# Delta-rule heads: 16-row diagonal blocks of the triangular inverse solved on VectorE instead of three block levels on TensorE

### Which function is being tuned?

```python
dn_qkv = silu(short_conv(dn_qkv, conv_w))          # 4 taps
dq, dk, dvv = split(dn_qkv)                        # 16 heads of 128
dq = l2norm(dq) * 128 ** -0.5; dk = l2norm(dk)
# per head and chunk of tokens (gated_delta_rule):
gam   = cumsum(g)
decay = where(i >= j, exp(gam[i] - gam[j]), 0)
kb    = kc * beta
lmat  = where(i > j, (kb @ kc.T) * decay, 0)
rhs   = concatenate([vc * beta, kb * exp(gam)])
sol   = triangular_solve(lmat, rhs, unit_diagonal=True)   # (I + L)^-1 rhs
qk    = (qc @ kc.T) * decay
# then a scan over the chunks with a 128x128 state
```

### Which lines change?

The inverse's diagonal blocks of 16 rows (levels 0 to 3 of the doubling) are no longer built level by level. VectorE masks and packs the strictly lower entries of the 32 blocks of a head, spreads them with one transposition, and solves row after row, 15 rows of a product and a sum each, with the growing solution (`solved`) in PSUM bank 6. The result is written to `XT`, TensorE transposes it, ScalarE copies it to `X`, and levels 4, 5 and 6 go on as before, all three now within unit 2 (`UPDATES` is 3; a level's name in the code, `lv`, is the one before it). The decay factors of a head are computed at the end of its fourth unit and no longer in the first unit of the next; the output of a head is written one unit later into the next head; the turns are dealt out differently over the units. The core of the diff (semaphore counts, buffer places and the SyncE loop are left out):

```diff
+SOLVED = 16
+FIRST_LEVEL = 3
+UPDATES = LEVELS - 1 - FIRST_LEVEL
...
+        solved = bank[6][:, 0:P].rearrange("p (c n) -> p c n", c=4)
+        egc = bank[6][:, T - 4:T]
...
-            return range(*((0, 2), (2, 5), (5, 8), (8, 10))[j] if n == MANY else (2 * j, 2 * j + 2))
+            return range(*((0, 1), (1, 4), (4, 7), (7, 10))[j] if n == MANY else ((0, 1), (1, 3), (3, 5), (5, 8))[j])
...
                     pe.wait_ge(bank_free[0], h * 2 + (B_DN // 2 + 2))
+                    pe.wait_ge(d_bb, h + 1)
                     for c in range(4):
                         mm = nc.tensor.transpose(bank4[6][:, c, :], cc(dv[p], c), ident)
                     mm.then_inc(d_p1, 1)
-                if j == 0 and k == 12:
-                    pe.wait_ge(d_b0, h + 1)
+                if j == 1 and k == 11:
+                    pe.wait_ge(d_x, h * (UPDATES + 1) + 1)
+                    pe.wait_ge(d_kv, h + 1)
                     for c in range(4):
-                        mm = nc.tensor.transpose(bank4[3][:, c, :], cc(bt[0], c), ident)
-                    mm.then_inc(d_b0t, 1)
-                if j in (1, 2) and k in (0, 6, 11):
-                    lv = 3 * (j - 1) + (0, 6, 11).index(k)
+                        mm = nc.tensor.transpose(bank4[5][:, c, :], cc(XT, c), ident)
+                    mm.then_inc(d_xt, 1)
+                if j == 2 and k in (1, 6, 11):
+                    lv = FIRST_LEVEL + (1, 6, 11).index(k)
+                    if lv == FIRST_LEVEL:
+                        pe.wait_ge(d_xc, h + 1)
...
-                    if 0 < lv < LEVELS - 1:
+                    if lv > FIRST_LEVEL:
                         for c in range(4):
                             mm = nc.tensor.transpose(bank4[6][:, c, :], cc(X, c), ident)
                     mm.then_inc(d_t1, 1)
-                if j in (1, 2) and k in (2, 8, 13):
-                    lv = 3 * (j - 1) + (2, 8, 13).index(k)
+                if j == 2 and k in (3, 8, 13):
+                    lv = FIRST_LEVEL + (3, 8, 13).index(k)
...
+            def decay_factors(h):
+
+                dve.wait_ge(d_egc, h + 1)
+                step(v.scalar_tensor_tensor(nbeg[:, :], bcol[:, :], -1.0, egc, ALU.mult, ALU.mult))
+                dve.wait_ge(d_dec, h + 1)
+                step(v.tensor_copy(masked[:, :, P // SOLVED, :], unit_rows[:, :].unsqueeze(1).to_broadcast([P, 4, SOLVED])))
+                v.tensor_tensor(bt[0][:, :], dec[:, :], BB[:, :], ALU.mult).then_inc(d_bb, 1)
+
+            def solve_blocks(h):
+
+                dve.wait_ge(d_p1, h * 4 + 1)
+                dve.wait_ge(d_bb, h + 1)
+                step(v.tensor_tensor(bank[4][:, :], bank[4][:, :], bt[0][:, :], ALU.mult))
+                step.sync()
+                step(v.tensor_tensor(masked[:, :, 0:P // SOLVED, :].rearrange("p c g s -> p c (g s)"), bank4[4],
+                                     b4(minus[:, :]), ALU.mult))
+                dve.wait_ge(d_kv, h + 1)
+                step(v.tensor_copy(solved, one32[:, :].unsqueeze(1).to_broadcast([P, 4, 32])))
+                step.sync()
+                step(v.tensor_reduce(packed_l[:, :, :], masked[:, :, :, :].rearrange("p c g s -> p c s g"), AX.X, ALU.add))
+                step.sync()
+                step(v.transpose(known[:, :, :], packed_l[:, :, :].rearrange("p c s -> p (c s)").unsqueeze(2)
+                                 .to_broadcast([P, 4 * SOLVED, 32])))
+                step.sync()
+                of_row = known[:, :, :].rearrange("p (c s) (g j) -> p c s g j", c=4, j=SOLVED)
+                x = solved.rearrange("p c (g s) -> p c g s", s=SOLVED)
+                for i in range(1, SOLVED):
+                    step(v.tensor_tensor(terms[:, :, :, 0:i + 1], of_row[:, :, i, :, 0:i + 1], x[:, :, :, 0:i + 1], ALU.mult))
+                    step.sync()
+                    step(v.tensor_reduce(x[:, :, :, i], terms[:, :, :, 0:i + 1], AX.X, ALU.add))
+                    step.sync()
+                v.tensor_tensor(XT[:, :].rearrange("p (c a n) -> p c a n", c=4, a=4),
+                                solved.unsqueeze(2).to_broadcast([P, 4, 4, 32]),
+                                inside[:, :].rearrange("p (a n) -> p a n", a=4).unsqueeze(1).to_broadcast([P, 4, 4, 32]),
+                                ALU.mult).then_inc(d_x, 1)
+
+            def query_decays(h):
+
+                dve.wait_ge(d_p1, h * 4 + 2)
+                step(v.tensor_tensor(qks[:, :], bank[3][:, :], dec[:, :], ALU.mult))
+
+            def later_levels(h, p):
+
+                dve.wait_ge(d_eg, h + 1)
+                v.tensor_tensor(qd[:, :], dq[p][:, :], eg[:, :], ALU.mult).then_inc(d_in, 1)
+                for lv in (FIRST_LEVEL, FIRST_LEVEL + 1):
+                    v.tensor_tensor(r4(bt[(lv + 1) % 2]), bank4[4], level(lv + 1), ALU.mult).then_inc(d_bt, 1)
...
                     if not first:
+                        if j == 0:
+                            solve_blocks(h - 1)
                         delta_part(h - 1, 1 - p, j, turns_between(units, j), next_turn)
-                        next_turn()
+                        if j:
+                            next_turn()
...
                         ins.then_inc(d_cv, 1)
                         if not first:
+                            if j == 0:
+                                query_decays(h - 1)
                             ahead_of_unit(h - 1, j)
...
+                        if j == 0 and not first:
+                            if not (isinstance(h, int) and h == 1):
+                                output(h - 2, p)
+                            later_levels(h - 1, 1 - p)
                     else:
-                        if not first:
+                        decay_terms(h)
+                        while queue:
                             next_turn()
                         dve.wait_ge(d_th, h * 4 + j + 1)
                         v.scalar_tensor_tensor(dz[p][:, :], th[:, :], 1.0, bank[1][:, :], ALU.add, ALU.mult
                                                ).then_inc(bank_free[1], 1)
-                        if not first:
-                            dve.wait_ge(bank_free[1], use)
-                            output(h - 1, 1 - p)
+                        decay_factors(h)
```

More of the change, by code:

```diff
@@ L79 @@
 MANY, FEW = 5, 4
-MANY_HEADS = 10
-C_MANY = TURN_A + TURN_G + TURN_0
-C_FEW = C_MANY + MANY * MANY_HEADS
+MANY_PAIRS, FEW_PAIRS = 5, 2
+C_ONE = TURN_A + TURN_G + TURN_0
+C_MANY = C_ONE + FEW
+C_FEW = C_MANY + 2 * MANY * MANY_PAIRS
 DBUF = 3
@@ L229, in hybrid_block @@
         dq, dk, dv, dz = zip(*[[dn(f"{x}{p}") for x in "qkvz"] for p in range(2)])
-        (cv, th, dsq, drs, BG, BB, eg, dec, qks, bt0, bt1, X, XT, T1, kdec, vb, qd) = [
-            dn(x) for x in ("cv", "th", "sq", "rs", "BG", "BB", "eg", "dec", "qks", "bt0", "bt1",
-                            "X", "XT", "T1", "kdec", "vb", "qd")]
-        bt = [bt0, bt1]
+        cv, th, dsq, drs, BG, BB, eg = [dn(x) for x in ("cv", "th", "sq", "rs", "BG", "BB", "eg")]
+        at_known = spots[0]
+        bt1, X, T1 = [dn(x) for x in ("bt1", "X", "T1")]
+        spots.pop(0)
+        XT, qks, bt0, kdec, vb, qd = [dn(x) for x in ("XT", "qks", "bt0", "kdec", "vb", "qd")]
+        dec = place("dn_dec", [P, T], F32, r1 + 2 * T * 4)
+        bt = [bt0, bt1]
+        known = place("dn_known", [P, 4 * SOLVED, 32], F32, at_known)
+        masked = place("dn_masked", [P, 4, P // SOLVED + 1, SOLVED], F32, at_known + 4 * T * 4 - 4 * (P + SOLVED) * 4)
+        solved = bank[6][:, 0:P].rearrange("p (c n) -> p c n", c=4)
+        egc = bank[6][:, T - 4:T]
+        terms = place("dn_terms", [P, 4, 32 // SOLVED, SOLVED], F32, r1 + 3 * T * 4 + 512)
+        packed_l = place("dn_packed", [P, 4, SOLVED], F32, r1 + 3 * T * 4 + 1024)
+        unit_rows = place("dn_unit_rows", [P, SOLVED], F32, r1 + 3 * T * 4 + 1280)
+        one32 = place("dn_one32", [P, 32], F32, r1 + 3 * T * 4 + 1344)
+        minus = place("dn_minus", [P, P], F32, r1 + 3 * T * 4 + 1472)
+        inside = place("dn_inside", [P, P], F32, offset["acst"] + 4 * T * 4)
         small = spots.pop(0)
@@ L238, in hybrid_block @@
         kcol = place("dn_kcol", [P, 4], F32, small + 128)
-        egc = place("dn_egc", [P, 4], F32, small + 160)
         nbeg = place("dn_nbeg", [P, 4], F32, small + 192)
@@ L330, in hybrid_block @@
         (d_th, d_cv, d_nrm, d_bc, d_dd, d_kc, d_eg, d_dec, d_egc, d_p1, d_bt, d_x, d_kv,
-         d_in, d_t1, d_t1c, d_xx, d_ks, d_r, d_v, d_vc, d_st, d_s, d_o, d_done, d_b0, d_b0t) = (
+         d_in, d_t1, d_t1c, d_xx, d_ks, d_r, d_v, d_vc, d_st, d_s, d_o, d_done, d_bb, d_xt, d_xc) = (
             sem("d_" + n) for n in (
                 "th", "cv", "nrm", "bc", "dd", "kc", "eg", "dec", "egc", "p1", "bt", "x",
-                "kv", "in", "t1", "t1c", "xx", "ks", "r", "v", "vc", "st", "s", "o", "done", "b0", "b0t"))
+                "kv", "in", "t1", "t1c", "xx", "ks", "r", "v", "vc", "st", "s", "o", "done", "bb", "xt", "xc"))
         s_oh, s_ol, s_back, s_mrg, s_mh, s_ml, s_x2, s_x2d = (
```

(119 more changed lines are left out.)

12 lines of the change are left out of this document (6 added, 6 removed).

### Where does the old version spend its time?

The page is one execution under the profiler, slowest core; times in us unless marked ns, Lnnn a source line. Parts: engine busy times, 40 slices in busy tenths (PEclk is TensorE's granted clock), DMA queues, the critical chain, the costliest instruction groups (busy, mean ns, idle before and its releaser), DMA issues.

```text
span 4826.9 us, 66035 instructions
## 1 busy us (share of the span) xinstructions
PE 4642.5 (96%) x24602; PEld 4186.0 (87%) x24602; DVE 2780.6 (58%) x4289; ACT 1655.7 (34%) x2209; POOL 2414.5 (50%) x1220
## 2 busy tenths in 40 slices
PE   3899999999999999999989999999999999999998
PEld 2788887788888888878859999999999999999997
DVE  7343422555555554254555688777772666666664
ACT  2322221444444444222233333322323333333333
POOL 2333333322232222333434688877775767767663
PEclk7999999999999999999999999999999999999999
DMA  9487778878777666567645566599996888888883
GB/s 368 159 269 251 252 237 286 286 252 257 250 249 251 221 221 200 210 246 242 258 153 196 185 200 207 177 325 356 355 354 239 292 307 323 302 315 311 308 322 124
DMA packets 370464, 1244.73 MB, mean 258 GB/s; under 512 B 47712, under 2 KB 113376, under 8 KB 313088
## 3 DMA queue, kind: packets, MB, share of 16 engines
q1 hardware_dynamic: 242576, 834.77, 51.2%
q0 software_dynamic: 49152, 268.67, 14.8%
q10 hardware_dynamic: 78576, 139.36, 8.3%
HBM read 1039.48 MB, written 201.59 MB: 257 GB/s over the span
## 4 chain that ended last, share of the span: by engine, by line
PE 53%; issue 35%; POOL 8%; DMA 1%; DVE 1%; ACT 1%; POOLq 0%; ACTq 0%; SPq 0%; DVEq 0%
PE bank L1047 7%; PE bank L1051 7%; PE bank L1049 7%; PE bank L1134 7%; PE bank L1136 7%; PE bank L1135 7%; POOL lo L641 7%; PE bank L730 3%; PE bank L732 3%; PE bank L734 3%; POOL lo L651 1%; PE bank L744 1%; POOL G_d L689 1%; DMA half<-ada_late 0%; DMA cf<-act_d 0%
## 5 line engine op out<-in xcount | busy, mean ns | idle before, releaser
L641 POOL TENSOR_TENSOR lo<-raw,hi 128x2048 fp32r<-128x2048 f32 x168 | 772.4, 4598 | 1632.6 <-ACT hi L1193 1632.6
L651 POOL TENSOR_TENSOR lo<-raw,hi 128x1024 fp32r<-128x1024 f32 x376 | 905.0, 2415 | 453.2 <-ACT hi L1510 449.4
L730 PE MATMUL bank<-xh,hi 128*128 128x512 f32 x2336 | 980.1, 420 | 17.4 <-POOL lo L641 9.7
L734 PE MATMUL bank<-xh,lo 128*128 128x512 f32 x2336 | 918.0, 393 | 0.0
L732 PE MATMUL bank<-xl,hi 128*128 128x512 f32 x2336 | 915.6, 392 | 0.0
L1510 ACT ACTIVATE hi<-raw 128x1024 fp32r<-128x1024 f32 x528 | 546.9, 1057 | 928.2 <-PE bank L1051 764.8
L1047 PE MATMUL bank<-xh,hi 128*128 128x384 f32 (+1 forms) x2176 | 740.9, 341 | 18.1 <-DVE xl L1788 8.8
L1051 PE MATMUL bank<-xh,lo 128*128 128x384 f32 (+1 forms) x2176 | 737.0, 339 | 0.0
L1049 PE MATMUL bank<-xl,hi 128*128 128x384 f32 (+1 forms) x2176 | 736.8, 339 | 0.0
L1134 PE MATMUL bank<-CH,hi 128*128 128x384 f32 x2048 | 692.6, 338 | 4.7 <-POOL lo L651 3.8
L1136 PE MATMUL bank<-CH,lo 128*128 128x384 f32 x2048 | 686.9, 335 | 0.0
(11 more groups left out here) (319 smaller groups left out, 6499.7 us busy)
## 6 DMA issues: line engine op xcount, KB each, us to landing
raw<-stream SPq DMA_DIRECT2D x528, 512.0 KB, 5.9
raw<-stream SPq DMA_DIRECT2D x168, 1024.0 KB, 6.9
turn_in<-stream SPq DMA_DIRECT2D x256, 512.0 KB, 5.8
rows_d<-turn_out SPq DMA_DIRECT2D x512, 256.0 KB, 5.5
half<-ada_late SPq DMA_DIRECT2D x128, 512.0 KB, 4.6
arow<-stream SPq DMA_DIRECT2D x32, 1024.0 KB, 5.8
G_d<-dn_zero ACTq DMA_DIRECT2D x16, 1536.0 KB, 6.7
act_d<-etile ACTq DMA_DIRECT2D x128, 192.0 KB
```

The costliest lines, as they stand in the source:

```text
L641: nc.gpsimd.tensor_tensor(lo[s][:, :], raw[s][:, :], hi[s][:, :].bitcast(F32), ALU.subtract).then_inc(raw_used[s], 1)
L651: nc.gpsimd.tensor_tensor(lo_h[slot], raw_h[h % 4], hi_h[slot].bitcast(F32), ALU.subtract).then_inc(f_lo[h % 4], 1)
L730: nc.tensor.matmul(out, hi[slot][:, w], at_k(x[0], k), start=(k == 0), stop=False, skip_group_check=True)
L734: mm = nc.tensor.matmul(out, lo[slot][:, w], at_k(x[0], k), start=False, stop=(k == KT - 1), skip_group_check=True)
```

### How fast was the old version?

| | before |
|---|---|
| time, median of 3 (lowest to highest), us | 4828.09 (4824.23 to 4834.16) |
| span of the profiled execution, us | 4826.9 |
| PE busy | 4642.5 us, 96% |
| PE weight loads busy | 4186.0 us, 87% |
| DVE busy | 2780.6 us, 58%, 4289 instructions |
| ACT busy | 1655.7 us, 34% |
| POOL busy | 2414.5 us, 50% |
| DMA | 1244.73 MB, mean 258 GB/s |

### What was predicted before the run?

The prediction took TensorE to set the pace, 99.3% busy in the delta heads. From 4828 us it took 101 us of TensorE work and added 58 us of waits: about 4785 us, range 4738 to 4828.

### Did it help?

Change in run time: +3.0%.

The change made the kernel slower: 4973.97 us (4967.15 to 4975.64, 4 runs) against 4828.41 (4824.23 to 4834.16), a ratio of 1.0298 (95% interval 1.0284 to 1.0313), 146 us more.

A forecast was written before the change was run, and what follows sets the result against it.

The forecast's parts named there:

- What TensorE is relieved of: Delta heads, TensorE: six groups of small products and three of transpositions go, 6.3 us a head, 101 us in 16 heads.
- The price of the solve: VectorE, each head: 30 serial steps at 0.25 us, 7.5 us; with a transposition and four passes about 13 us.
- The way to a slower kernel that was named: Solve steps cost 0.40 us through PSUM and a semaphore: 4.5 us more wait a head, 4857 us; chance of slower 0.12.
- Where TensorE first misses VectorE: Unit 2, first update left: TensorE waits about 2.3 us a head behind the solve, two convolutions and two turns.
- the 3.6 us a head that the prediction gave back: TensorE's waits in each head, 2.3 us in unit 2 and 1.3 us for the decay product; 58 us in all.
- The decay product: Before the values are transposed: TensorE waits 1.3 us a head for the product that must now be done by then.

### Why was the prediction wrong?

**The main cause.** The change moved work from TensorE to a chain on VectorE that TensorE waits for in every head. The waits, with the low clock behind them, cost 256 us against the 110 that the change takes from TensorE's work: 146 us slower. The chain is late for two reasons: the solve's 30 serial steps (8.2 us a head), and instructions that stand still behind GpSimd's 4.6 us subtraction or behind turns (transpositions of expert weights) waiting for DMA. Clearing part of these hold-ups and changing the order, with the whole solve kept, brought the kernel from 4974 to 4851 us; leaving out 28 of the 30 steps then took it to 4718, and no such wait was left. The sizes, 123 and 132 us, depend on the order in which the causes are taken away, since one wait hides another: with the decay product still colliding, the same 28 steps were worth only 27 us.

**How much of the 132 us is the solve's own.** In the kernel of 4851 us hold-ups were left that the shorter solve made good. In its heads with ten turns TensorE waited 7.0 us, and a turn had kept the solve from its start for 4.6 to 4.9 of them; in two of the three others it waited 3.7 us, and 1.5 of them were a 64-element copy that GpSimd held. What is left for the solve in its place ahead of the convolution is 2.2 to 2.4 us of wait a head, an estimate from these differences; no run shows a whole solve with nothing held up ahead of it.

**What TensorE is relieved of: right.** The prediction said 6.3 us a head, 101 us in all, from six groups of products at 0.83 us and three of transpositions at 0.44. With 28 of the solve's 30 steps left out, and with them the waits, the head's period was 60.5 us in place of 67.7, 7.2 us less, and the kernel 110 us faster than before.

**The price of the solve: right.** It said 30 steps at 0.25 us, 7.5 us, and about 13 us in all. The steps took 0.27 us each, 8.2 us; from the first masking product to the write of the result it was 15.6 us, 1.5 of them a wait for ScalarE. The way to a slower kernel that was named, steps at 0.40 us, did not happen.

**Where TensorE first misses VectorE: the step that failed.** The prediction had TensorE wait 2.3 us a head in unit 2, for the first update of the inverse that is left. The wait was in unit 1: the solve stands ahead of unit 0's convolution, the convolution's result is squared by ScalarE, and TensorE wants the squares at step 10 of unit 1, for the norm of q. That wait was 4.5 us a head; there was none at the update. Moving a 12-element scaling that GpSimd held up left 0.2 to 0.9 us of it, as long as TensorE also waited for the decay product; with the decay product clear, 3.6 to 4.2 us came back. In place of the 3.6 us a head that the prediction gave back, TensorE waited 13.0 us, in three waits, in a head with ten turns and 8.8, in two, in the others, before the low clock. The slack of a stage is set by its first reader, and a reader outside the changed part (here the norm of the next head) counts as well.

**The decay product: right place, wrong size.** 1.3 us of wait was estimated for the decay product that must now be ready before the values are transposed; it was 4.3. A 64-element copy ahead of it ran for 2.5 us, where it takes 0.19 alone, because it began inside GpSimd's subtraction. Moving that copy alone changed nothing (4970 us): the product, with both inputs in SBUF, then stood behind the same subtraction, 2.9 us in place of 0.68.

**What was not in the sum at all.** First, the 12-element scaling of the convolution's taps, unchanged by the diff, fell into the subtraction because the solve now ends there: 3.8 us in place of 0.13. Moving it alone gave 64 us back. Second, in the ten heads with ten turns the copy of the state came 4.2 us late: a turn stood ahead of unit 2's convolution and waited for its rows. VectorE's timeline after:

```profile
1726.71 1.25 DVE L1910 STREAM_TRANSPOSE turn_out<-turn_in 128x1024 f32<-128x1024 f32 x1 [5.52 <-DMA turn_in<-stream]
...
1728.45 0.73 DVE L2109 TENSOR_SCALAR dn_cv<-bank,dn_cw 128x512 f32<-128x512 f32 x1
...
1731.45 0.28 DVE L1988 COPY dn_s<-wide 128x128 f32<-128x128 f32 x1
```

Dealing the turns otherwise removed this wait, but took only 17 us off (4868 to 4851 us, with the decay product already clear), since a turn then stood ahead of the solve. Third, TensorE's clock: after each such wait it ran at the lower level for a few microseconds, 1.6 us lost each time. In a head with ten turns 60.5 us of work, 13.0 of waits and 4.8 of low clock make 78.3, where 78 to 81 were measured.

**What stays open.** How much of the decay product's 4.2 us was the collision and how much the order at the head's end: one kernel changed both, and its 39 us are their sum, less the wait that came back at the squares. By the product's length inside and outside the subtraction (2.93 and 0.68 us) the collision is about 2.3 us of it, an estimate. A whole solve that does not stand ahead of the convolution was not tried, nor one with every small copy clear of GpSimd.

### What carries over to other kernels?

Work moved off the busiest engine is paid again if that engine waits for it: follow the new chain to its first reader, through every engine and into the next iteration, and compare its length with what the busy engine has to do until then; the other engine's busy share told nothing of it here. When small VectorE instructions share SBUF with GpSimd work, look for tiny ones with long durations that end together with a GpSimd instruction, and place them where GpSimd is idle. Remove waits together before judging one: taken singly they pass their time on to the next.

### What did the runs show of the hardware?

- A VectorE scaling of 12 elements within SBUF took 3.8 us (median of 16) when it began inside a GpSimd subtraction of 128x2048, and 0.16 us outside; a 64-element copy 2.5 and 0.19 us; a 512-element product of two SBUF tiles 2.9 and 0.68 us. The 4-element product with one input in PSUM just ahead of them, within the same subtraction, took 0.14 us, and a 512-element product with one input in PSUM 0.65.
- In the kernel with the decay product clear of GpSimd, 128x512 matmuls behind a TensorE wait of 3.64 us began 0.43 us apart, the lower clock level, and from 1124.8 on 0.23 apart, the higher one. In the kernel with both small instructions moved, behind a wait of 0.59 us, they began 0.23 us apart at once. The lines of the longer wait, from TensorE's timeline:

```profile
1120.17 1.29 PE L1021 MATMUL bank<-dn_sq,ones 128*128 128x512 f32 x2 [3.64 <-ACT dn_sq L1461]
...
1121.69 0.63 PE L748 MATMUL bank<-xl,hi 128*128 128x512 f32 x1
1122.12 0.63 PE L750 MATMUL bank<-xh,lo 128*128 128x512 f32 x1
...
1124.80 0.40 PE L748 MATMUL bank<-xl,hi 128*128 128x512 f32 x1
1125.03 0.40 PE L750 MATMUL bank<-xh,lo 128*128 128x512 f32 x1
```

The Trainium skill, TensorE: Matmul & The Clock Gate, Part 1, describes these two levels, with the lower one after idling; the traces agree on the levels.
